# Stick-breaking attention with keys in partitions, latent attention by chunks, Fox decay in one product

## The diff under test

Stick-breaking takes its logits with keys in partitions, for a chunk of two heads at a time. The strict mask is added by a product of the identity with `strict_r`, the sums over later keys come from a product with the triangular `suffix_of` and with ones, and the exponentials are then the operand of the output product without transposes. Latent attention goes by chunks of two heads, with the mask set by a memset in PSUM and the scale put into the queries. The stages of both stand between the input tiles, which come in another order (`LATENT_ORDER`); banks are taken oldest first. In the Fox layer both halves of the decay are stacked in 128 partitions and subtracted by one product per head, and the forget row is computed chunk by chunk beside the first query tile.

```diff
         if layer == 0:
-            names += halves("cqkv") + ["kr"] + halves("sbq", "sbk", "sbv") + ["uq", "ukv"]
...
+LATENT_ORDER = [("cqkv", 0), ("cqkv", 1), ("sbq", 0), ("sbk", 0), ("ct", 0), ("ct", 1), ("kr",), ("sb", "Z", 0),
+                ("sb", "Z", 1)] + [("uq", t, n) for t in range(TT) for n in range(2)] + [
+    ("uk", j) for j in range(4)] + [("uv", 0), ("uv", 1), ("krt",), ("sbq", 1), ("sbk", 1), ("sb", "S", 0),
+                                    ("sb", "S", 1)] + [("qt", j) for j in range(4)] + [
+    ("sb", "Z", 2), ("sb", "Z", 3), ("mla", "L", 0), ("sbv", 0), ("mla", "L", 1), ("mla", "T", 0), ("sb", "O", 0),
+    ("sb", "O", 1), ("sbv", 1), ("mla", "T", 1), ("sb", "S", 2), ("sb", "S", 3), ("mla", "O", 0), ("mla", "O", 1),
+    ("mla", "L", 2), ("o0",), ("sb", "O", 2), ("sb", "O", 3), ("mla", "L", 3), ("mla", "T", 2), ("mla", "T", 3),
+    ("mla", "O", 2), ("mla", "O", 3)]
+
...
+        stick = [arena[:, c * 768:(c + 1) * 768] for c in range(4)]
+        softplus_e = [cut(768), cut(768)]
+        mla_probs = [qtok[:, 0:768], qtok[:, 768:1536], stick[0], stick[1]]
+        mla_probsT = [xn[:, 0, 0:768], xn[:, 1, 0:768]]
+        suffix_of = cut(P)
+        ident_r, strict_r = rounded("ident_r", P, top[0]), rounded("strict_r", P, top[0] + P)
+        top[0] += 2 * P
+        latent_hi, latent_lo = rounded("latent_hi", 4 * T, latent_at[0]), rounded("latent_lo", 4 * T, latent_at[1])
+        latent = qtok[:, 0:4 * T]
 
         assert top[0] >= unit_base + 44 * T
...
-        minus_head = rounded("minus_head", 16, top[0] + 768)
-        top[0] += 784
+        decay_parts = rounded("decay_parts", 384, top[0])
+        minus_head = rounded("minus_head", 16, top[0] + 384)
+        top[0] += 400
         decay = cut(384)
...
+                    def stick_logits(c):
+
+                        in_sbuf("sbq", c // 2)
+                        in_sbuf("sbk", c // 2)
+                        pe.wait_ge(stick_masks_ready, 1)
+                        banks = [begin("sb", "Z", c, hh) for hh in range(2)]
+                        for s, at_ in ((0, 0), (1, T)):
+                            for hh in range(2):
+                                r = 64 * hh
+                                mm(banks[hh][:, at_:at_ + T - s * P], kT_b[r:r + 64, c * T + s * P:c * T + (s + 1) * P],
+                                   qT_b[r:r + 64, c * T + s * P:(c + 1) * T], start=s == 0, stop=False)
+                        for hh in range(2):
+                            diagonal = banks[hh][:, 0:512].rearrange("p (b n) -> p b n", b=2)[:, :, 0:P]
+                            mm(diagonal, ident_r[:, :], strict_r[:, :].unsqueeze(1).to_broadcast([P, 2, P]),
+                               start=False, stop=True).then_inc(psum_full, 1)
+
+                    def stick_suffixes(c):
+
+                        pe.wait_ge(softplus_ready, c + 1)
+                        for hh in range(2):
+                            b, sp_ = begin("sb", "S", c, hh), softplus_e[c % 2][:, hh * 384:(hh + 1) * 384]
+                            mm(b[:, 0:T], suffix_of, sp_[:, 0:T], start=True, stop=False)
+                            mm(b[:, P:T], ones[:, 0:P], sp_[:, T:384], start=False, stop=False)
+                            mm(b[:, T:384], suffix_of, sp_[:, T:384], start=False, stop=True).then_inc(psum_full, 1)
+
+                    def stick_outputs(c):
+
+                        in_sbuf("sbv", c // 2)
+                        pe.wait_ge(stick_probs_ready, c + 1)
+                        chunk_outputs("sb", c, stick[c], lambda h, m: v_b[:, m * 512 + h * 64:m * 512 + (h + 1) * 64])
+
+                    def mla_logits(c):
+
+                        in_sbuf("qt", c)
+                        in_sbuf("uk", c)
+                        in_sbuf("krt")
+                        for hh in range(2):
+                            b, a = begin("mla", "L", c, hh), (2 * c + hh) * T
+                            mm(b[:, 0:T], qT_a[0:96, a + P:a + T], kT_a[0:96, a:a + T], start=True, stop=False)
+                            mm(b[:, T:384], qT_a[0:96, a:a + P], kT_a[0:96, a:a + P], start=False, stop=True)\
+                                .then_inc(psum_full, 1)
+
+                    def mla_transposes(c):
+
+                        pe.wait_ge(mla_probs_ready, c + 1)
+                        chunk_transposes("mla", c, mla_probs[c])
+
...
+            def chunk_outputs(name, c, pT_, value):
+
+                b = begin(name, "O", c)
+                for m, at_ in ((0, 0), (1, P)):
+                    for hh in range(2):
+                        last = mm(b[64 * hh:64 * hh + 64, at_:T], value(2 * c + hh, m),
+                                  pT_[:, hh * 384 + m * T:hh * 384 + m * P + T], start=m == 0, stop=m == 1)
+                last.then_inc(psum_full, 1)
 
...
+                    token_half("cqkv.0", T, key=("cqkv", 0), by_chunk=True)
+                    token_half("cqkv.1", T, key=("cqkv", 1))
+                    feature_half("sbq.0", key=("sbq", 0))
+                    feature_half("sbk.0", key=("sbk", 0))
+                    latent_transposes()
                     token_half("kr", 32, key=("kr",))
+                    stick_logits(0)
+                    stick_logits(1)
+                    latent_queries()
+                    latent_keys()
+                    latent_values()
+                    key_rope_transposes()
+                    feature_half("sbq.1", key=("sbq", 1))
+                    feature_half("sbk.1", key=("sbk", 1))
+                    stick_suffixes(0)
+                    stick_suffixes(1)
+                    query_transposes()
+                    stick_logits(2)
+                    stick_logits(3)
+                    mla_logits(0)
+                    token_half("sbv.0", T, key=("sbv", 0))
+                    mla_logits(1)
+                    mla_transposes(0)
+                    stick_outputs(0)
+                    stick_outputs(1)
+                    token_half("sbv.1", T, key=("sbv", 1))
+                    mla_transposes(1)
+                    stick_suffixes(2)
+                    stick_suffixes(3)
+                    mla_outputs(0)
+                    mla_outputs(1)
+                    mla_logits(2)
+                    row_half("o0", 2, 0)
+                    stick_outputs(2)
+                    stick_outputs(3)
+                    mla_logits(3)
+                    row_half("o0", 2, 1)
+                    row_half("o0", 3, 0)
+                    mla_transposes(2)
+                    row_half("o0", 3, 1)
+                    mla_transposes(3)
+                    row_half("o0", 0, 0)
+                    mla_outputs(2)
+                    mla_outputs(3)
+                    row_half("o0", 0, 1)
+                else:
+                    forget, query = tile("ff"), tile("fq0.0")
+                    forget_bank, query_bank = begin("ff"), begin("fq0", 0)
+
+                    def columns(kn, k, at_, m):
+                        return tuple(w.rearrange("p (k n) -> p k n", k=DC)[:, k, at_:at_ + m] for w in kn[0:2])
+
+                    for k in k_order():
+                        x_ready(k)
+                        last = product3(forget_bank[0:16, 0:T], columns(forget, k, 0, 16), x_part(k),
+                                        k == 0, k == DC - 1, forget[2])
+                        if k == DC - 1:
                             last.then_inc(psum_full, 1)
                         for o in range(2):
...
-                        for part in (decay_hi, decay_lo):
-                            for hh in range(2):
-                                h = 2 * c + hh
-                                mm(banks[hh][:, 0:384], minus_head[0:16, h:h + 1].to_broadcast([16, P]),
-                                   part[0:16, :], start=part is decay_hi, stop=False)
+                        for hh in range(2):
+                            h = 2 * c + hh
+                            mm(banks[hh][:, 0:384], minus_head[:, h:h + 1].to_broadcast([P, P]),
+                               decay_parts[:, :], start=True, stop=False)
...
+                    def softplus_abs(c):
+
+                        for hh in range(2):
+                            act.wait_ge(bank_read[bank("sb", "Z", c, hh)], read("sb", "Z", c, hh))
+                        return A(softplus_e[c % 2], stick[c], ACT.Abs)
+
+                    def softplus_exp(c):
+
+                        return A(softplus_e[c % 2], softplus_e[c % 2], ACT.Exp, scale=-1.0)
+
+                    def softplus_ln(c):
+
+                        A(softplus_e[c % 2], softplus_e[c % 2], ACT.Ln, bias=1.0).then_inc(softplus_ln_done, 1)
+
+                    def stick_exp(c):
+
+                        for hh in range(2):
+                            act.wait_ge(bank_read[bank("sb", "S", c, hh)], read("sb", "S", c, hh))
+                        A(stick[c], stick[c], ACT.Exp).then_inc(stick_probs_ready, 1)
+
+                    def mla_exp(c):
+
```

(240 more changed lines are left out.)

398 lines of the change are left out of this document (130 added, 268 removed).

## The computation

```python
def mla_block(q_blk, blk, k, v):
    t = blk * Q_BLOCK + jnp.arange(Q_BLOCK)
    s = jnp.arange(k.shape[2])
    allowed = (s[None, :] // CHUNK) <= (t[:, None] // CHUNK)
    logits = jnp.einsum('bhqd,bhkd->bhqk', q_blk, k).astype(jnp.float32) * (MLA_NOPE + MLA_ROPE) ** -0.5
    w = jax.nn.softmax(jnp.where(allowed, logits, -jnp.inf), axis=-1)
    return jnp.einsum('bhqk,bhkd->bhqd', w.astype(v.dtype), v)

def stick_breaking_block(q_blk, blk, k, v):
    t = blk * Q_BLOCK + jnp.arange(Q_BLOCK)
    s = jnp.arange(k.shape[2])
    past = s[None, :] < t[:, None]
    z = jnp.einsum('bhqd,bhkd->bhqk', q_blk, k).astype(jnp.float32) * SB_DIM ** -0.5
    log_beta = jax.nn.log_sigmoid(z)
    log_rem = jnp.where(past, jax.nn.log_sigmoid(-z), 0.0)
    between = lax.cumsum(log_rem, axis=3, reverse=True) - log_rem
    att = jnp.where(past, jnp.exp(log_beta + between), 0.0)
    return jnp.einsum('bhqk,bhkd->bhqd', att.astype(v.dtype), v)

def forgetting_block(q_blk, blk, k, v, dcum):
    t = blk * Q_BLOCK + jnp.arange(Q_BLOCK)
    s = jnp.arange(k.shape[2])
    causal = s[None, :] <= t[:, None]
    d_t = lax.dynamic_slice_in_dim(dcum, blk * Q_BLOCK, Q_BLOCK, axis=2)
    logits = (jnp.einsum('bhqd,bhkd->bhqk', q_blk, k).astype(jnp.float32) * FOX_DIM ** -0.5
              + d_t[..., :, None] - dcum[..., None, :])
    w = jax.nn.softmax(jnp.where(causal, logits, -jnp.inf), axis=-1)
    return jnp.einsum('bhqk,bhkd->bhqd', w.astype(v.dtype), v)

def mixer_mla_sb(x, w_in, q_norm_g, w_uq, kv_norm_g, w_ukv, w_out, cos, sin):
    b, s, _ = x.shape
    h = x @ w_in
    c_q, c_kv, k_rope, sb_qkv = jnp.split(h, [Q_LORA, Q_LORA + KV_LORA, IN_A], axis=-1)
    q = (rms_norm(c_q, q_norm_g) @ w_uq).reshape(b, s, MLA_HEADS, MLA_NOPE + MLA_ROPE).transpose(0, 2, 1, 3)
    q_nope, q_rope = jnp.split(q, [MLA_NOPE], axis=-1)
    q = jnp.concatenate([q_nope, apply_rope(q_rope, cos, sin)], -1)
    kv = (rms_norm(c_kv, kv_norm_g) @ w_ukv).reshape(b, s, MLA_HEADS, MLA_NOPE + MLA_V).transpose(0, 2, 1, 3)
    k_nope, v_a = jnp.split(kv, [MLA_NOPE], axis=-1)
    k_rope = apply_rope(k_rope[:, None], cos, sin)
    k_a = jnp.concatenate([k_nope, jnp.broadcast_to(k_rope, (b, MLA_HEADS, s, MLA_ROPE))], -1)
    o_a = sweep_query_blocks(lambda qb, i: mla_block(qb, i, k_a, v_a), q)
    q_b, k_b, v_b = sb_qkv.reshape(b, s, 3, SB_HEADS, SB_DIM).transpose(2, 0, 3, 1, 4)
    o_b = sweep_query_blocks(lambda qb, i: stick_breaking_block(qb, i, k_b, v_b), q_b)
    return jnp.concatenate([o_a, o_b], -1) @ w_out

def mixer_fox(x, w_in, b_f, w_out):
    b, s, _ = x.shape
    h = x @ w_in
    qkv, f_logit = jnp.split(h, [3 * FOX_HEADS * FOX_DIM], axis=-1)
    q, k, v = qkv.reshape(b, s, 3, FOX_HEADS, FOX_DIM).transpose(2, 0, 3, 1, 4)
    log_f = jax.nn.log_sigmoid((f_logit + b_f).astype(jnp.float32))
    dcum = lax.cumsum(log_f, axis=1).transpose(0, 2, 1)
    o = sweep_query_blocks(lambda qb, i: forgetting_block(qb, i, k, v, dcum), q)
    return o @ w_out

def second_block(x, p, ...):
    cos, sin = rope_tables(x.shape[1], MLA_ROPE)
    for i in range(DEPTH_2):
        j = i // 2
        if i % 2 == 0:
            mix = mixer_mla_sb(x, a_w_in[j], a_q_norm[j], a_w_uq[j], a_kv_norm[j],
                               a_w_ukv[j], a_w_out[j], cos, sin)
        else:
            mix = mixer_fox(x, c_w_in[j], c_b_f[j], c_w_out[j])
        x = layer_norm(DEEPNORM_ALPHA * x + mix, ln1_g[i], ln1_b[i])
        x = layer_norm(DEEPNORM_ALPHA * x + swiglu(x, ffn_w1[i], ffn_w3[i], ffn_w2[i]), ln2_g[i], ln2_b[i])
        x = x + jax.nn.sigmoid(x @ ple_w_gate[i] + ple_b_gate[i]) * (p[i] @ ple_w_proj[i])
    return x
```

## The kernel as it stood

| | before |
|---|---|
| median of 3 runs | 1238.32 us (1237.19 to 1238.75) |
| profiled execution, its own time | 1238.07 us |
| its span in the trace | 1236.3 us |
| granted TensorE clock, mean over the span | 0.959 |
| TensorE busy | 1116.1 us (90%) |
| VectorE busy | 761.7 us (62%) |
| ScalarE busy | 535.2 us (43%) |
| stage of the latent and stick-breaking attention | 472 to 622 us |
| stage of the Fox attention | about 866 to 1000 us |

### Its profile

One profiled execution on the slowest core, in us unless ns is written; L12 is line 12 of the kernel. 1 busy time (PEld: TensorE's weight loads), 2 busy tenths in 40 slices (PEclk: granted clock), 3 DMA queues, 4 the chain that ended last, 5 costly groups with the idle time before them and its releaser, 6 DMA issues.

```text
span 1236.3 us, 18462 instructions
## 1 busy us (share of the span) xinstructions
PE 1116.1 (90%) x7844; PEld 1013.9 (82%) x7844; DVE 761.7 (62%) x966; ACT 535.2 (43%) x723; POOL 0.2 (0%) x4
## 2 busy tenths in 40 slices
PE   6779889969999989956979999998899979999997
PEld 4779777759998878954779999888799779999887
DVE  2664556857775456267486666458475786656467
ACT  4562327354433334475543333334454543333333
POOL 0000000000000000000000000000000000000000
PEclk9888999989999998987999999999899999999999
DMA  9632664215555535410224554542533334554541
GB/s 388 262 115 105 273 241 168 103 68 173 190 183 193 186 137 221 162 69 3 100 103 171 186 189 173 202 170 104 222 137 137 110 130 171 188 187 174 202 170 35
DMA packets 33697, 200.93 MB, mean 163 GB/s; under 512 B 3152, under 2 KB 4688, under 8 KB 11984
## 3 DMA queue, kind: packets, MB, share of 16 engines
q1 hardware_dynamic: 32048, 190.30, 42.5%
q10 hardware_dynamic: 1568, 9.46, 2.0%
HBM read 198.70 MB, written 1.05 MB: 162 GB/s over the span
## 4 chain that ended last, share of the span: by engine, by line
PE 72%; DVE 16%; ACT 6%; DMA 3%; issue 2%; SPq 0%; DVEq 0%; ACTq 0%
PE bank L598 21%; PE bank L604 21%; PE bank L603 21%; DVE w_lo L1637 5%; DMA raw<-wstream 3%; DVE hT_lo L1655 2%; PE bank L867 1%; PE bank L781 1%; ACT w_hi L1187 1%; PE bank L691 1%; DVE hT_hi L1654 1%; PE bank L723 1%; PE bank L674 1%; DVE x_res L2102 1%; PE bank L774 1%
## 5 line engine op out<-in xcount | busy, mean ns | idle before, releaser
L1637 DVE TENSOR_TENSOR w_lo<-raw,w_hi 128x2048 fp32r<-128x2048 f32 (+1 forms) x159 | 358.3, 2257 | 159.9 <-ACT w_hi L1187 153.8
L1187 ACT ACTIVATE w_hi<-raw 128x2048 fp32r<-128x2048 f32 (+1 forms) x159 | 299.5, 1886 | 268.3 <-PE bank L598 238.0
L598 PE MATMUL bank<-hT_hi,w_hi 128*128 128x256 f32 (+1 forms) x1360 | 391.1, 288 | 21.2 <-DVE w_lo L1637 14.0
L603 PE MATMUL bank<-hT_lo,w_hi 128*128 128x256 f32 (+1 forms) x1360 | 388.6, 286 | 0.0
L604 PE MATMUL bank<-hT_hi,w_lo 128*128 128x256 f32 (+1 forms) x1360 | 388.5, 286 | 0.0
L598 PEld LDWEIGHTS bank<-hT_hi,w_hi 128*128 128x128 f32 (+1 forms) x1360 | 262.9, 193 | 24.9 <-DVE w_lo L1637 15.5
L603 PEld LDWEIGHTS bank<-hT_lo,w_hi 128*128 128x128 f32 (+1 forms) x1360 | 262.9, 193 | 0.5
L604 PEld LDWEIGHTS bank<-hT_hi,w_lo 128*128 128x128 f32 (+1 forms) x1360 | 262.7, 193 | 0.6
L598 PE MATMUL bank<-w_hi,hT_hi 128*128 128x256 f32 (+3 forms) x448 | 145.0, 324 | 31.6 <-DVE w_lo L1637 17.0
L604 PE MATMUL bank<-w_hi,hT_lo 128*128 128x256 f32 (+3 forms) x448 | 141.6, 316 | 0.0
L603 PE MATMUL bank<-w_lo,hT_hi 128*128 128x256 f32 (+3 forms) x448 | 141.5, 316 | 0.0
(11 more groups left out here) (284 smaller groups left out, 1040.4 us busy)
## 6 DMA issues: line engine op xcount, KB each, us to landing
raw<-wstream SPq DMA_DIRECT2D x179, 1024.0 KB, 4.9
arena<-prow ACTq DMA_DIRECT2D x2, 2560.0 KB, 11.0
x_res<-x ACTq DMA_DIRECT2D x1, 1024.0 KB, 14.5
rows<-prow ACTq DMA_DIRECT2D x2, 512.0 KB, 13.3
out<-x_res SPq DMA_DIRECT2D x4, 256.0 KB, 2.2
const_sb<-const ACTq DMA_DIRECT2D x1, 872.0 KB, 8.5
raw<-wstream SPq DMA_DIRECT2D x1, 768.0 KB, 4.0
raw<-wstream SPq DMA_DIRECT2D x1, 544.0 KB, 3.7
```

Of the source, the lines that this page charges most:

```text
L598: ins = mm(o, a[0], b[0], start=start, stop=False)
L603: mm(o, a[0], b[1], start=False, stop=False)
L1187: A(w_hi[n % HI][:, 0:m], raw[:, slot % RAW, 0:m], ACT.Copy).then_inc(weights_rounded, 1)
L1637: V.tensor_tensor(w_lo[slot][:, 0:m], raw[:, slot, 0:m], w_hi[n % HI][:, 0:m].bitcast(F32), ALU.subtract).then_inc(weights_split, 1)
```

## Measured

New time over old: 0.9665, so faster.

| | before | after |
|---|---|---|
| median | 1237.76 us | 1196.24 us (1193.6 to 1201.45, 4 runs) |
| ratio after / before | | 0.9665, 95% interval 0.9631 to 0.9698 |
| span of the profiled execution | 1236.3 us | 1195.9 us |
| granted clock over the span | 0.959 | 0.964 |
| latent layer's stage (first split of its input to the next layer norm's scaled rows) | 465.29 to 631.95: 166.7 us | 464.66 to 597.43: 132.8 us |

The median fell by 41.5 us, the span by 40.4. Of the span, 33.9 us left in the latent stage and 6.5 in the Fox stage. Between the two stages both kernels need 231.3 us, and the rest differs by under 1 us.

A forecast was written before the change was run, and what follows sets the result against it. TensorE, 90% busy, bounds the kernel; 24 us of idle time closed plus about 6 at low clock less 2 for greater work make 28, plus 2.5 in Fox and 0 for the forget row: 30.5 us, 1208 us, range 1196 to 1222.

The forecast's parts named there:

- the reason given for the idle time: Latent attention stage: TensorE waits for ScalarE and VectorE; weight products needing none of this, put between those steps, fill the holes.
- What TensorE has to do hardly changes: Latent stage: 24 of 48 transposes (9.6 us) go; triangular sums, an estimated 6.5 us, and a mask product come.
- 24 us of idle time close, 7 stay: Latent stage: of TensorE's 31 us idle over 150 us, 7 stay (start, split wait, first latent logits), giving 24.
- the first logits of the latent heads: Latent stage: one of the waits expected to remain within the 7 us of TensorE idle time.
- The work at a low clock shrinks by 6 us: Latent stage: running nearer full clock shrinks low-clock work by about 6 us; the greater work takes back 2.
- the two of 5.3 and 6.0 us that the prediction called the longest: Latent attention stage before the change: TensorE's two longest waits among those for ScalarE and VectorE.
- The risk that the forecast named for the slower side: Fixed-order VectorE and ScalarE steps wait for each other around eight banks, opening more holes: about 1245 us; slower 0.03.
- 2.5 us in the Fox layer, and nothing for the forget row: Fox layer: 16 products of 331 ns go, at an estimated half: 2.5 us; forget row beside first query tile: 0.

## Review

### Why the prediction was right, and where its terms were too small

The forecast was 1208 us, 30 us less than before, with a range down to 1196; the kernel took 1196.24 us, 41.5 less. That is 0.24 us inside the range, while the new kernel's own runs went from 1193.6 to 1201.45 us: that it fell inside is partly luck. The direction was right, and so was the place, TensorE's idle time in the latent layer. The terms were too small, and the reason given for the idle time was only half of it.

**The main cause.** TensorE starved in the latent layer's attention stage, and both halves of the change feed it: the new order and the lighter arithmetic. The stage went from 166.7 to 132.8 us, TensorE's idle time in it from 35.4 to 8.2 us. Steps back from the new kernel, one put on the other, measure the parts in the traces:

| kernel | stage, us | step | TensorE idle | clock |
|---|---|---|---|---|
| after the change | 132.8 | | 8.2 | 0.94 |
| four input tiles' products put back ahead of the attention steps | 144.1 | 11.3 | 16.9 | 0.92 |
| the whole old order of steps, new arithmetic | 150.1 | 6.0 | 20.5 | 0.90 |
| old order, and VectorE's 12 us of scans and mask additions put back on unused data | 160.8 | 10.7 | 29.8 | 0.88 |
| before the change | 166.7 | 5.9 | 35.4 | 0.88 |

The order is worth 17.3 us by the traces and VectorE's removed work 10.7. What is left, 5.9, was not taken apart: steps of two heads, no transposes and copies of the stick probabilities, and banks handed out oldest first. The ladder gives each part in this sequence only; VectorE's work alone, put back into the new order, cost 11.4 us. Each stage is one trace; by the medians of four runs the order is worth 21.2 us and VectorE's work on top of it 7.2.

**"What TensorE has to do hardly changes": right.** I had 5 us less for transposes and 6.5 us more for the triangular sums. 863 matmuls stand in the stage before and after, and busy time times mean clock is 115.4 and 117.0 us.

**"24 us of idle time close, 7 stay": right in kind, too small.** Idle time fell by 27.2 us, from 35.4 to 8.2; I had counted it over 150 us of the stage (31 us) and not over the 166.7 us from the split of the input to the next norm. Of the 8.2 us, 2.7 are at the end, where the next norm is computed, 2.6 are waits for split weights, and 1.8 stand before one output product; the first logits of the latent heads, which I had counted in, wait for nothing.

**"The work at a low clock shrinks by 6 us": too small.** Busy time fell by 6.7 us although the work rose by about 1.6, so the clock gave roughly 8 us. The granted clock rose where the holes were filled: from 540 to 564 it was 0.72 and then 0.58 in the kernel before, from 537 to 561 it is 1.00 in the new one, and with the four tiles moved back it was 0.86 and 0.72 from 549 to 573.

**The reason given for the idle time was incomplete.** The prediction read the holes as a matter of order, products that "need none of this" put between the steps; that VectorE loses the scans and the mask additions it named, but gave it no term. Yet with 12 us of unused work put back in front of the subtraction of the stick sums, VectorE was busy 92.66 of 144 us and the kernel still took 1207.85 us, 11.6 more. TensorE waited 6.2 us with a weight product ready, because the stick sums kept its PSUM banks until VectorE, in its fixed order, had subtracted them. So it isn't enough that a product needs nothing from the attention steps: it needs a bank, and the steps hold it. The kernel before already had such a wait, between the two of 5.3 and 6.0 us that the prediction called the longest:

```profile
PE bank L598 <- ACT arena L1478: 5.4, 1, 5.4
```

That is a product of the latent values' weights, whose operands the products just ahead of it had used. It waited until ScalarE, which had the softplus of the sticks to do first, copied the query rows out of its bank. The new kernel has no such wait left. The risk that the forecast named for the slower side, steps that wait for each other around the eight banks, exists; VectorE's lighter load is one thing that keeps the new kernel clear of it.

**"2.5 us in the Fox layer, and nothing for the forget row": too small and wrong.** The stage lost 6.5 us. With the decay back in two products it was 3.3 us longer, 0.21 us for each of the 16 products where I had 0.16. With the forget row back ahead of the first query tile, and that tile's second half split on VectorE after the decay's sums, it was 2.8 us longer; 1.7 of them are TensorE waiting for split weights, 5.3 us in place of 3.6. I had weighed only that the decay comes later, and missed that VectorE now splits a tile while it waits for the logarithm; whether that or the products beside the query tile gave the 2.8 us is not shown. The Fox stage of four kernels with the same Fox code took 0.8 us less than the new kernel's, so both sizes are sure to about that. The medians, 4.8 and 6.2 us above the new kernel's, say more, but the new kernel's runs spread over 8 us.

Together: 27.2 + 6.7 us in place of 28, and 6.5 in place of 2.5.

### What to carry to other kernels

A stage whose busiest engine waits on a chain through two others gained here from independent products put into the chain, and separately from work taken off the chain, even on an engine that is 60% busy: that share says nothing about whether its work stands in front of a bank that must come free. Work of the same size on unused data, put back at that place, prices it. An independent product still needs a bank: ask which step must free it. Where an engine in a fixed order waits for another, it is worth trying to put a weight split or a copy ahead of that wait.

### What the runs showed of the hardware that was not expected

The clock stood at its lower level while TensorE had work without a gap. In the kernel after, the stretches around the 32-column key products and the logits that contract over 64 partitions are:

```profile
483.00:492.00 9.00, 9.00 (x78) 9.00 (x77) 2.70 (x4) 2.23 (x3) 0.00 (x0) 1.00 0.48 180
492.00:495.50 3.50, 2.68 (x25) 2.48 (x23) 2.24 (x4) 3.50 (x6) 0.00 (x0) 0.93 0.49 152
495.50:501.50 6.00, 6.00 (x29) 6.00 (x29) 0.00 (x0) 0.09 (x1) 0.00 (x0) 0.50 0.21 89
501.50:508.50 7.00, 7.00 (x28) 5.56 (x29) 3.31 (x8) 1.29 (x1) 0.00 (x0) 0.50 0.06 8
```

After 0.82 us of idle time among the first narrow products the granted clock was 0.50, which is the 1.2 GHz level, for 13 us in which TensorE was busy 13.00 us. One product of 32 columns took 0.26 us and then 0.37:

```profile
494.66 0.26 PE L601 MATMUL bank<-w_hi,hT_hi 128*128 128x32 f32 x1
...
496.15 0.37 PE L601 MATMUL bank<-w_hi,hT_hi 128*128 128x32 f32 x1
```

In the kernel before no idle time came first. TensorE worked without a gap from 474.78 us, on the same key products from 480.64, and the clock fell among them:

```profile
485.47 0.26 PE L604 MATMUL bank<-w_hi,hT_lo 128*128 128x32 f32 x1
...
485.98 0.37 PE L604 MATMUL bank<-w_hi,hT_lo 128*128 128x32 f32 x1
```

There, after a wait of 0.9 us, weight products of 256 columns followed and the clock was back at 1.00 at 493 us; in the kernel after it stayed low until 508.5. By the two levels, the 13 us of the kernel after would be an estimated 6 us shorter at the full clock; no run tried it. The Trainium skill, TensorE: Matmul & The Clock Gate, section "What's actually happening", says that the throttled state is the default and that activity of the array releases it, with 1.2 and 2.4 GHz as the two states. The trace agrees on the levels (0.50 and 1.00); it also shows the lower one over 13 us in which the profile counts TensorE as busy throughout.
